# Four identity products behind each level's 32x32 products in the rounds of a bidirectional scan

## Chip, cores and metric

The kernel runs on one core of one Trainium2 chip, in one launch. The metric is the device time of that launch in microseconds (us). Three runs of the kernel before gave 1396.2 us in the median (1393.66 to 1397.52).

## What is computed

The reference is one inference step of a trunk layer, for 128 context tokens and 256 latent tokens (width 1024): adaLN conditioning, an input projection, a Mamba-2 scan and an RWKV-7 scan in parallel, both in two directions, an output projection, and a mixture of 32 experts. The part that matters here is the RWKV-7 scan:

```python
def wkv7_scan(r, w, k, v, kk, a, s0):
    """S <- S diag(w) - (S kk)(kk*a)^T + v k^T ; y = S r. Inputs (b,l,h,n); s0 (b,h,n_v,n_k)."""
    def step(s, inp):
        r_t, w_t, k_t, v_t, kk_t, a_t = inp
        sa = jnp.einsum('bhij,bhj->bhi', s, kk_t)
        s = s * w_t[:, :, None, :] - sa[..., None] * (kk_t * a_t)[:, :, None, :] + v_t[..., None] * k_t[:, :, None, :]
        return s, jnp.einsum('bhij,bhj->bhi', s, r_t)
```

Nothing of what is computed depends on the change: its products are read by nobody.

## The kernel before, in words

Everything is fp32. The three tiles of 128 tokens (one of context, two of latent tokens) stand side by side, T = 384 columns. The kernel goes through conditioning, input projection and Mamba scan, then through eight rounds of the RWKV scan, then through output projection, routing and experts. Each engine has its own instruction stream, written out by hand, and semaphores order them.

A **round** handles one pair of heads (of 16) for all tokens and both directions, by the chunked form of the scan: the 128 steps of a tile become matrix products, for which the inverse of a triangular 128x128 matrix is needed, for each of 12 units (2 heads x 2 directions x 3 tiles). The 12 units stand in three groups s = 0, 1, 2. `round_pe` (L567) is TensorE's part of a round and is written out eight times in the instruction stream (L1721 to L1725): one call alone, six in a Python loop, one last. In a round come, in this order:

- the small gram products of the three groups (`compact_grams`, L485 and L492), the first large gram pair (`gram_pair`, L513) and the MEAN product of the round before (L468);
- **four levels** (L584 to L600), which build the inverses of the twelve 32x32 diagonal blocks by doubling. In each level `blocks_32` (L525, products on L531) runs six times, three times for y = diag x and three times for z = xT y, each time 16 products of 32x32 that fill the array's diagonal. Between the halves ScalarE copies y out of PSUM (L754), and behind the second half VectorE merges z into x under a mask (L930) and transposes it (L933). The next level's first half of a group waits for the L930 of this group. Behind the second half TensorE gets other work of the round: `fill` (products that prepare the next round or finish the round before, L440, L445, L468) and `gram_pair` 1, 2 and 3 (L513, L521). In level 4 `gram_pair` 4 (L521) stands between the halves and nothing behind the second;
- the pair products (L544, L548), the V_T transposes (L450), the half inverses (L557, L563), the G_UP product (L453), and the two merging steps (L616, L624);
- right sides, states and outputs (L637 to L688) with the last fills (L457, L461).

`keep_warm` (L413) issues n products of the 128x128 identity with itself into a place in PSUM that nobody reads. It is used in 13 places outside the rounds, with 181 products in all, and nowhere inside a round. A product in fp32 has two records in the trace, each with a weight load of its own: L416 has 362 records.

The engines' streams of a round that face TensorE's are `round_act` (L747) and `round_dve` (L890). VectorE's has, between the merges of two levels, the masking of a gram pair (L902, L905, L911), the tail of the round before (L881 to L888) and the start of the next one (L840, L841, L844). L440 (KSQ, in level 1) waits for L841.

The code of the levels:

```python
            for l in range(1, 5):
                for s in range(3):
                    pe.wait_ge(x_ok, c * 15 + (3 * l - 3 + s + 1))
                    blocks_32(pe, s, 0, diag(s), xc[s]).then_inc(yl_ps, 1)
                if l == 4:
                    gram_pair(pe, c, arr, 4)
                for s in range(3):
                    pe.wait_ge(yl_ok, c * 12 + (3 * l - 3 + s + 1))
                    ...
                    blocks_32(pe, s, P, xcT[s], yc[s]).then_inc(zl_ps, 1)
```

Of the kernel before, what the change touches and what calls it, by code (L numbers as in the profile page):

```python
# [21 lines left out]
T = NTILE * P  # L22
GRID = 64
BLK = 512
# [78 lines left out]
def program(nc, a, out):  # L103
    ctx = ExitStack()
    with ctx:
# [6 lines left out]
        ps = ctx.enter_context(nc.psum_tensor("ps", [P, 8, 512], F32))  # L112
# [300 lines left out]
        def keep_warm(pe, place, n):  # L413

            for _ in range(n):
                pe.matmul(place, ident[:, :], ident[:, :], start=True, stop=True)  # L416
# [53 lines left out]
        def diag(s):  # L470
            return ax[s].rearrange("p h (d x) -> p h d x", d=2)[:, :, :, 0:32]
# [28 lines left out]
        def gram_pair(pe, c, arr, p):  # L500

            if p == 0:
                pe.wait_ge(inv_sb, c * 9 + 2)
            else:
                if p == 1:
                    pe.wait_ge(inv_sb, c * 9 + 3)
                pe.wait_ge(gram_rd, c * 10 + (2 * p - 1))
            if p < 3:
                for d in range(2):
                    j = TJ[p][d]  # L510
                    for h in range(2):
                        k = slice(64 * h, 64 * h + 64)
                        mm = pe.matmul(ps[:, gram_bank(p, h), 256 * d:256 * d + 256], kap[k, d, j, :],  # L513
                                       arr[k, d, j, :, :].rearrange("p a t -> p (a t)"), start=True, stop=True)
            else:
                for i, s in enumerate(((0, 1), (2,))[p - 3]):
                    for d in range(2):
                        j, o = TJ[s][d], P * (2 * i + d)
                        for h in range(2):
                            k = slice(64 * h, 64 * h + 64)  # L520
                            mm = pe.matmul(ps[:, gram_bank(p, h), o:o + P], be[k, d, j, :], arr[k, d, j, 1, :],  # L521
                                           start=True, stop=True)
            mm.then_inc(gram_ps, 1)

        def blocks_32(pe, s, o, lhs, rhs):  # L525

            for h in range(2):
                for d in range(2):
                    for q in range(4):
                        r, m = slice(32 * q, 32 * q + 32), o + 32 * (2 * h + d)  # L530
                        mm = pe.matmul(ps[r, 2 * s + 1, m:m + 32], lhs[r, h, d, :], rhs[r, h, d, :], start=True, stop=True,  # L531
                                       tile_position=(32 * q, 32 * q), skip_group_check=True)
            return mm
# [33 lines left out]
        def round_pe(pe, c, b, prev, nxt):  # L567
# [3 lines left out]
            def fill(*numbers):  # L571
                for n in numbers:
                    if n >= KSQ and nxt:
                        prep_pe(pe, c, n)
                    elif n < KSQ and prev:
                        tail_pe(pe, c, n, c - 1)
# [7 lines left out]
# [8 lines that stand above are left out]
                    if l > 1:  # L592
                        pe.wait_ge(xT_ok, c * 12 + (3 * l - 6 + s + 1))
                    blocks_32(pe, s, P, xcT[s], yc[s]).then_inc(zl_ps, 1)
                if l > 1:
                    fill(*{2: (W_UP, W_UP + 1), 3: (A_UP, A_UP + 1), 4: ()}[l])
                if l < 4:
                    gram_pair(pe, c, arr, l)
                if l == 1:
                    fill(VAR, KSQ)  # L600
# [876 lines left out]
        def _(pe):  # L1477
# [241 lines left out]
            pe.wait_ge(aux_dve, 2)  # L1719
            pe.sem_inc(aux_ps, 2)  # L1720
            round_pe(pe, 0, 0, False, True)  # L1721
            for i in range(3):
                round_pe(pe, i * 2 + 1, 1, True, True)
                round_pe(pe, i * 2 + 2, 0, True, True)
# [726 lines left out]
```

## Time and profile before

| | |
|---|---|
| median of three runs | 1396.2 us |
| lowest and highest | 1393.66 and 1397.52 us |
| profiled execution: time | 1387.72 us |
| profiled execution: span, first to last instruction | 1386.0 us |
| mean granted clock of TensorE | 0.922 |
| the eight rounds, in the span | from 484.7 to 892.5 us |

A granted clock of 1.0 means 2.4 GHz and 0.5 means 1.2 GHz; values between are means over a stretch. In the views, PE is TensorE's matmul side and PEld its weight loads, DVE is VectorE, ACT ScalarE, POOL GpSimd. "issue" as what ended a wait means that the profile shows no other engine and no data transfer for which the engine waited. All durations below come from the profiled execution; its own time is 8.5 us under the median of the three runs.

### The profile page before, as it was taken

How to read it: one execution, taken by the hardware profiler on the slowest of the kernel's cores; microseconds unless marked ns; L12 is line 12 of the kernel's file. 1: busy time of each engine (PE TensorE's matmuls, PEld its weight loads, DVE VectorE, ACT ScalarE, POOL GpSimd, SP SyncE). 2: the span in 40 equal slices, each digit the busy share in tenths (PEclk: the TensorE clock that was granted, in tenths of full speed). 3: DMA queues.
4: the chain of work that ended last, by engine and by line, in shares of the span. 5: the costliest groups of instructions: out<-in, count | busy, mean ns of one | idle time of the engine just before them, and what ended most of it. 6: DMA issues, size and time to landing. Idle time of an engine off the chain costs nothing.

```text
span 1386.0 us, 35887 instructions
## 1 busy us (share of the span) xinstructions
PE 1188.3 (86%) x15682; PEld 781.3 (56%) x15682; DVE 578.7 (42%) x1372; ACT 335.2 (24%) x698; POOL 137.8 (10%) x186
## 2 busy tenths in 40 slices
PE   6998999998767778988979978899999888988980
PEld 3554465555665666766757766645575445555540
DVE  1453014444787466566656655200451222121124
ACT  2121011111214544444435442300110000000002
POOL 5000000001320330320320220000000000000001
PEclk9999989999878889879889898899999999999995
DMA  9455551363200000000000001230488999999964
GB/s 340 139 212 213 182 182 62 120 113 54 52 0 1 6 4 9 9 9 5 10 8 5 9 4 64 101 143 0 139 297 292 367 369 369 369 368 366 360 251 154
DMA packets 139515, 199.62 MB, mean 144 GB/s; under 512 B 11892, under 2 KB 100215, under 8 KB 139383
## 3 DMA queue, kind: packets, MB, share of 16 engines
q1 hardware_dynamic: 135104, 184.87, 40.2%
q10 hardware_dynamic: 3415, 9.60, 1.7%
q0 software_dynamic: 864, 3.15, 0.7%
q8 instruction: 112, 1.84, 0.5%
q14 instruction: 20, 0.16, 0.0%
HBM read 181.87 MB, written 15.73 MB: 143 GB/s over the span
## 4 chain that ended last, share of the span: by engine, by line
PE 77%; DVE 9%; issue 7%; DMA 3%; ACT 3%; POOL 0%; DVEq 0%; POOLq 0%; SPq 0%; ACTq 0%
PE ps L1530 15%; PE ps L1151 9%; PE ps L1140 7%; PE ps L1755 6%; PE ps L1169 5%; PE ps L531 4%; PE ps L1573 3%; PE ps L563 2%; PE ps L513 2%; PE ps L416 1%; DVE misc L2206 1%; DMA ring_a<-in_w_in 1%; PE ps L637 1%; PE ps L521 1%; PE ps L1492 1%
## 5 line engine op out<-in xcount | busy, mean ns | idle before, releaser
L1530 PE MATMUL ps<-hT,ring_a 128*128 128x384 f32 x624 | 206.6, 492 | 2.5 <-DVE hT L2060 2.5
L1530 PEld LDWEIGHTS ps<-hT,ring_a 128*128 128x128 f32 x624 | 119.2, 192 | 85.7 <-issue 4.5
L531 PE MATMUL ps<-ring_a 32*32 32x32 f32 x6144 | 74.2, 199 | 38.3 <-issue 38.2
L1140 PEld LDWEIGHTS ps<-scratch,misc 128*128 128x128 f32 x864 | 97.8, 192 | 14.1 <-issue 14.1
L1140 PE MATMUL ps<-scratch,misc 128*128 128x128 f32 x864 | 101.2, 277 | 0.2 <-DVE scratch L1185 0.2
L531 PEld LDWEIGHTS ps<-ring_a 32*32 32x32 f32 x6144 | 66.2, 111 | 57.4 <-issue 51.2
L2138 DVE SCALAR_TENSOR_TENSOR um_a<-ps,mum,um_a 128x127 f32 (+3 forms) x162 | 67.3, 416 | 70.5 <-ACT um_a L1894 41.7
L1192 DVE COPY um_a<-ps 128x1024 f32<-128x1024 f32 x18 | 22.0, 1224 | 162.3 <-PE ps L1140 162.3
L1151 PE MATMUL ps<-ring_a,um_a 128*64 128x512 f32 x288 | 63.8, 595 | 12.6 <-DVE um_a L1192 12.6
L1151 PE MATMUL ps<-misc,um_a 128*64 128x512 f32 x144 | 63.8, 593 | 12.3 <-issue 10.9
L1208 ACT ACTIVATE um_a<-ps 128x256 f32<-128x256 f32 x18 | 6.9, 383 | 242.3 <-PE ps L1151 242.3
L1399 POOL TENSOR_TENSOR hT<-tri,la 128x512 f32<-128x512 f32 x24 | 24.7, 1058 | 357.9 <-PEq L1607 319.3
L1471 POOL DMA_INDIRECT um_a<-expert_rows,wdt x6 | 6.7, 1123 | 447.8 <-DMA expert_rows<-um_a 441.9
L1573 PE MATMUL ps<-ring_a,hT 128*128 128x512 f32 x96 | 45.6, 635 | 5.6 <-DMA ring_a<-in_w_in 5.6
L1151 PEld LDWEIGHTS ps<-ring_a,um_a 128*64 128x64 f32 x288 | 20.9, 137 | 49.2 <-issue 49.2
L1202 DVE COPY um_a<-ps 128x256 f32<-128x256 f32 x18 | 7.6, 424 | 98.2 <-PE ps L1160 98.2
L416 PEld LDWEIGHTS ps<-ident 128*128 128x128 f32 x362 | 45.0, 204 | 3.8 <-issue 3.5
L416 PE MATMUL ps<-ident 128*128 128x128 f32 x362 | 45.6, 286 | 1.6 <-DVE mixm L2259 1.6
L930 DVE COPY_PREDICATED ring_a<-lvl,ps 128x128 f32<-128x128 int32 x96 | 26.9, 280 | 40.1 <-PE ps L531 40.1
L1755 PE MATMUL ps<-ring_a,um_a 128*128 128x512 f32 x96 | 41.5, 592 | 0.0
L1894 ACT ACTIVATE um_a<-ps,mum 128x384 f32 x24 | 13.9, 580 | 109.4 <-PE ps L1530 109.4
L2206 DVE SCALAR_TENSOR_TENSOR misc<-misc,dt,ring_a 128x128 f32<-128x128 f32 x96 | 37.0, 456 | 7.4 <-ACT misc L1918 7.4
(417 smaller groups left out, 2053.6 us busy)
## 6 DMA issues: line engine op xcount, KB each, us to landing
ring_a<-in_w_ada SPq DMA_DIRECT2D x12, 2048.0 KB, 12.4
ring_a<-in_w_in SPq DMA_DIRECT2D x11, 2048.0 KB, 9.1
ring_a<-in_moe_w_gate SPq DMA_DIRECT2D x18, 1024.0 KB, 10.5
ring_a<-in_moe_w_up SPq DMA_DIRECT2D x18, 1024.0 KB, 11.9
ring_a<-in_moe_w_down SPq DMA_DIRECT2D x18, 1024.0 KB, 8.9
misc<-in_moe_w_gate SPq DMA_DIRECT2D x18, 512.0 KB, 8.8
misc<-in_moe_w_up SPq DMA_DIRECT2D x18, 512.0 KB, 9.9
um_a<-in_moe_w_down SPq DMA_DIRECT2D x9, 1024.0 KB, 9.2
```

The source lines that it names most:

```text
L416: pe.matmul(place, ident[:, :], ident[:, :], start=True, stop=True)
L513: mm = pe.matmul(ps[:, gram_bank(p, h), 256 * d:256 * d + 256], kap[k, d, j, :], arr[k, d, j, :, :].rearrange("p a t -> p (a t)"), start=T ...
L531: mm = pe.matmul(ps[r, 2 * s + 1, m:m + 32], lhs[r, h, d, :], rhs[r, h, d, :], start=True, stop=True, tile_position=(32 * q, 32 * q), skip ...
L563: mm = pe.matmul(ps[z, 2 * s + q % 2, o:o + 32], merge_of(s, d, h)[r], xcT[s][r, h, d, :], start=True, stop=True, tile_position=(32 * q, 6 ...
L1140: mm = pe.matmul(ps[:, k // 4, P * (k % 4):P * (k % 4) + P], h2[:, j, P * k:P * k + P], pick[:, j, :], start=(j == 0), stop=(j == NTILE - 1))
L1151: mm = pe.matmul(ps[h, 2 + b, :], xgT[:, b, k, h], gate_up_tile(b, x, k), start=(k == 0), stop=(k == KT - 1), tile_position=(0, CH * x), s ...
L1169: mm = pe.matmul(ps[h, 5 + c, :], hidT[:, b, k, h], wdn[b][x][:, k, BLK * c:BLK * c + BLK], start=(k == 0), stop=(k == 1), tile_position=( ...
L1530: mm = pe.matmul(ps[:, t % 4 if isinstance(t, int) else t, 0:T], slot(n)[:, k, P * c:P * c + P], hT[:, k, :], start=(k == 0), stop=(k == K ...
L1573: mm = pe.matmul(ps[:, i % 4, :], hT[:, k, P * j:P * j + P], slot(n)[:, k, :], start=(k == 0), stop=(k == KT - 1))
L1755: mm = pe.matmul(ps[:, 2 * j + c, :], src[:, P * j:P * j + P], w[:, k, BLK * c:BLK * c + BLK], start=(kk_ == 0), stop=(kk_ == 15))
L2138: step(dve.scalar_tensor_tensor(dst, src, mus(m), dst, ALU.mult, ALU.add), i)
L2206: ins = dve.scalar_tensor_tensor(seg[:, j, 4 * d + h, :], seg[:, j, 4 * d + h, :], dt[:, j, ds(grp * 8 + (16 * d + 4 * q + h), 1)], msc[:, ...
```

## The change

One line is added in `round_pe`. Behind the second half of every level, ahead of the fills and the gram pair, TensorE issues four identity products of 128x128 into columns 384 to 511 of PSUM bank 7 (T is 384, BLK is 512).

```diff
                         pe.wait_ge(xT_ok, c * 12 + (3 * l - 6 + s + 1))
                     blocks_32(pe, s, P, xcT[s], yc[s]).then_inc(zl_ps, 1)
+                keep_warm(pe, ps[:, 7, T:BLK], 4)
                 if l > 1:
                     fill(*{2: (W_UP, W_UP + 1), 3: (A_UP, A_UP + 1), 4: ()}[l])
                 if l < 4:
```

That is 4 products x 4 levels x 8 rounds = 128 products. No wait and no semaphore goes with them.

## Rows read from the trace of the kernel before

**Rows 1.** The page: busy time, share of the span and instructions of each engine.

```profile
PE 1188.3 (86%) x15682; PEld 781.3 (56%) x15682; DVE 578.7 (42%) x1372; ACT 335.2 (24%) x698; POOL 137.8 (10%) x186
```

**Rows 2.** Waits of TensorE in the rounds (485 to 890 us): total, times, longest.

```profile
PE ps L531 <- issue: 38.2, 27, 2.3
...
PE ps L440 <- DVE misc L841: 2.7, 5, 1.3
PE ps L445 <- issue: 2.2, 1, 2.2
...
PE ps L521 <- issue: 1.7, 1, 1.7
```

**Rows 3.** Timeline of TensorE, levels 2 to 4 of the fifth round: start, us, line.

```profile
699.64 2.18 PE L531 MATMUL ps<-ring_a 32*32 32x32 f32 x192
701.75 0.92 PE L445 MATMUL ps<-um_a,stw 64*128 64x384 f32 x4
...
704.27 1.37 PE L531 MATMUL ps<-ring_a 32*32 32x32 f32 x127 [0.41 <-issue]
707.71 0.59 PE L531 MATMUL ps<-ring_a 32*32 32x32 f32 x40 [2.07 <-issue]
708.23 0.92 PE L445 MATMUL ps<-um_a,stw 64*128 64x384 f32 x4
...
711.84 0.44 PE L531 MATMUL ps<-ring_a 32*32 32x32 f32 x29 [1.07 <-issue]
...
715.73 0.26 PE L531 MATMUL ps<-ring_a 32*32 32x32 f32 x6 [1.83 <-issue]
```

**Rows 4.** The DMA view of 700 to 716 us, in 40 slices of 0.4 us.

```profile
GB/s 0 0 0 0 41 0 0 0 0 0 0 0 0 41 0 0 0 0 0 0 0 0 41 0 0 0 0 0 0 0 0 0 0 41 0 0 0 0 0 0
...
q8 instruction: 4, 0.07, 1.8%
```

**Rows 5.** The DMA view of 485 to 890 us: packets, MB, share.

```profile
q8 instruction: 90, 1.47, 1.5%
```

**Rows 6.** Stretches: length, busy, granted clock (behind POOL); levels of each round, then all rounds.

```profile
484.72:511.00 26.28, 20.39 (x948) 15.82 (x946) 14.12 (x39) 12.99 (x25) 2.49 (x3) 0.87 0.02 4
533.94:562.44 28.50, 22.12 (x950) 16.52 (x950) 18.29 (x49) 11.30 (x25) 4.83 (x4) 0.88 0.02 5
586.19:611.22 25.03, 20.61 (x940) 15.29 (x943) 17.64 (x47) 11.30 (x25) 3.68 (x4) 0.92 0.02 4
636.60:663.38 26.78, 21.23 (x951) 16.78 (x950) 17.40 (x47) 11.30 (x25) 3.11 (x3) 0.87 0.02 4
687.69:715.79 28.10, 20.90 (x950) 15.37 (x950) 18.29 (x49) 11.30 (x25) 5.28 (x5) 0.94 0.02 4
739.58:764.50 24.92, 20.64 (x948) 15.51 (x950) 17.70 (x48) 11.30 (x25) 3.68 (x4) 0.92 0.02 4
789.85:814.51 24.66, 19.54 (x951) 14.88 (x950) 17.48 (x47) 11.30 (x25) 3.10 (x3) 1.00 0.02 5
839.28:867.61 28.33, 21.39 (x941) 16.51 (x940) 16.24 (x44) 5.64 (x17) 0.00 (x0) 0.76 0.15 59
484.72:892.50 407.78, 350.06 (x11481) 276.03 (x11480) 242.81 (x605) 176.83 (x441) 72.25 (x70) 0.86 0.04 12
```

**Rows 7.** Stretches of L557, L563 and L453, rounds 1 and 5.

```profile
513.36:518.29 4.93, 3.94 (x148) 2.88 (x146) 4.82 (x6) 2.96 (x10) 4.66 (x5) 1.00 0.03 7
...
717.71:724.26 6.55, 6.55 (x147) 4.77 (x146) 4.36 (x6) 3.24 (x10) 2.73 (x5) 0.50 0.01 3
```

**Rows 8.** The chain that ended last: the identity products at two other places.

```profile
21.50 3.58 PE ps L416 x32
...
985.65 5.36 PE ps L416 x48
```

**Rows 9.** Timeline of TensorE, the same gram pair in the eighth round at both clocks.

```profile
849.38 2.08 PE L513 MATMUL ps<-scratch,misc 64*128 64x256 f32 x8
...
854.88 1.13 PE L513 MATMUL ps<-scratch,misc 64*128 64x256 f32 x8
```

## Prediction

> **What bounds the kernel now.** The page's busy shares come first: TensorE is busy for 1188.3 us of 1386.0 us, VectorE for 42% [rows 1]. So TensorE sets the pace, and the question is what fills the 407.78 us of the eight rounds, in which it is busy for 350.06 us [rows 6]. The view of waits says what stands in the rest. In the levels TensorE hardly waits for another engine: five waits of L440 for VectorE's L841 are 2.7 us. It stands for "issue", 38.2 us ahead of L531, 2.2 ahead of L445 and 1.7 ahead of L521, 42.1 us in 29 waits [rows 2].
>
> The timeline shows what that is. The waits of the fifth round end at 704.27, 707.71, 711.84 and 715.73 us, 3.4 to 4.1 us apart, and between the first two stand exactly 127 records of matmuls, which ran in 1.37 us and then left the engine idle for 2.07 us [rows 3]. In the same stretch the queue "instruction" moved 4 packets, 0.07 MB, in the slices that begin at 701.6, 705.2, 708.8 and 713.2 us: one ahead of the end of each wait [rows 4]. Over the rounds there are 90 such packets [rows 5] for 11481 matmuls [rows 6], again one for 127 or 128. I read it so: TensorE's code comes in blocks that hold 127 pairs of weight load and matmul; a block is asked for when the one before it begins, and no block can begin sooner than about 3.6 us after the last one did. A block of 32x32 products alone runs in 1.4 us and waits for the rest.
>
> **The unit costs.** 32 records of identity products took 3.58 us, 48 took 5.36 us: 0.112 us a record, two records a product, 0.224 us a product at the high clock [rows 8]. The four of one level are 0.89 us. For the low clock (1.2 GHz) I take the ratio of the same gram pair at both, 2.08 and 1.13 us [rows 9]: 1.6 us a level.
>
> **The change, part by part.**
>
> *Work.* 128 products x 0.224 = 28.6 us on TensorE. It stands on the path: the fill and gram pair behind it are late by it, and so is VectorE's masking of that pair. VectorE's merges (L930, L933) need nothing of it. Ends: 28.6 us, or 51 us if all ran at the low clock. I take 28.6: most of the levels run at the high one.
>
> *What the waits for code hide.* A group of four products costs nothing as far as its block would have ended with a wait. Round five gives the share [rows 3]. Level 2 ends at 701.75 in a block that ends with 0.41 us of wait, so 0.41 us is hidden. Level 3 ends at 708.23 in one that ends with 1.07 us: all 0.89 us is hidden. Level 4 ends behind 715.73, at the start of a block that goes on into slower products and ends with no wait: nothing; its wait of 1.83 us came ahead of the group. Level 1 ends ahead of 699.64, in a block with gram pair and fill and no wait listed behind it: nothing. That is 1.30 of 3.57 us, 36%. Over 32 levels, 0.36 x 28.6 = 10.4 us hidden. Ends: none of it, and 20 us, if 22 of the 29 waits fell to blocks that hold a group; they are 1.45 us long in the mean, enough for one.
>
> *More code.* 256 records are 512 instructions, and at 127 pairs a block two blocks more in eight rounds. Each new one brings its share of waits: the eight level stretches have 7579 matmuls [rows 6], 60 blocks, and 42.1 us of waits [rows 2], 0.7 us a block. I take +1.4 us; ends 0 and 7.2 us (two whole blocks of 3.6). Since it is two blocks to a small fraction, code behind the rounds keeps its place in its blocks, and I cost it at 0.
>
> *Waits of other engines.* With 0.89 us more behind the products of level 1, L440 finds L841 done: 2.7 us saved [rows 2]; behind level 4 the first pair products find their merge done (0.3 us for all rounds is my guess; 0 at least). Together -3.0 us. PSUM bank 7 is read by ScalarE for the odd fills, in other columns or at other times; cost 0, hidden or not, since no wait goes with it. No DMA, and nothing on SP's or POOL's queue, is moved; a later round start moves stw's loads with it.
>
> *The clock.* The granted clock over the levels of the eight rounds is 0.87, 0.88, 0.92, 0.87, 0.94, 0.92, 1.00 and 0.76 [rows 6]. With two levels, 1.0 and 0.5, the low share is twice what is missing: 26.28 x 0.26 + 28.50 x 0.24 + 25.03 x 0.16 + 26.78 x 0.26 + 28.10 x 0.12 + 24.92 x 0.16 + 0 + 28.33 x 0.48 = 45.6 us. Over all rounds it is 407.78 x 0.28 = 114 us. What did the engine do before a fall? In the fifth round a wait for code of 1.83 us ends at 715.73 [rows 3], and the stretch from 717.71 us on is at 0.50 [rows 7]; in the eighth the clock changes between two gram pairs 5.5 us apart [rows 9]. Dense products behind the short ones give the clock something to stay up for. But they stand only at level ends, four in some 26 us, and the falls in the second half of a round (L557, L563) have at most the last of them ahead. I take a third of the levels' 45.6 us and a tenth of the other 68: 22 us that change from low to high. What is 1 us at the low clock worth? The stretch L557 to L453 took 6.55 us at 0.50 and 4.93 us at 1.00 [rows 7]: 0.25 us for each. In the levels, up to 0.46 for gram pairs [rows 9], less for the 32x32 products that wait for code anyway. At 0.28: -6.2 us. Ends: 0, and -25 us, if all of the levels' 45.6 us and half of the rest turned high at 0.31.
>
> **The sum.** 28.6 - 10.4 + 1.4 - 3.0 - 6.2 = +10.4 us. The profiled execution took 1387.7 us, so 1398.1 us for it; it lies 8.5 us (0.6%) under the median of the three runs. On the median of 1396.2 us the sum gives **1406.6 us**, 0.7% slower. A measurement of this kernel can tell about 0.3% from no change, 4.2 us.
>
> **Rivals.**
>
> *The clock wins (faster).* Place: the levels and the stretch L557 to L563 behind them. Each fall there comes when short products and waits for code leave the array idle; a group in each level could be enough to stop nearly all of them. Price: -20 us instead of -6.2, so -3 us; with 15 us hidden instead of 10.4, -8 us: 1388 us. It decides once clock gain and hiding together are over 27 us. For it: the seventh round has a clock of 1.00 in its levels and the shortest stretch, 24.66 us, the eighth has 0.76 and 28.33 us. Against it: the fifth has 0.94 and 28.10 us [rows 6], so the waits for code set the length more than the clock does. Chance 0.20.
>
> *A draw.* Hiding of 15 us and a clock gain of 10 us: 28.6 - 15 + 1.4 - 3 - 10 = +2 us, 1398 us. Chance 0.20.
>
> *Nothing is hidden.* If "issue" is a pause that comes whatever the code does (each of 29 waits keeps its length), the work is exposed in full: 28.6 + 1.4 - 3.0 - 3 (a small clock gain) = +24 us: 1420 us. For it: the profile only says "issue". Against it: the even spacing and the packets [rows 3, 4]. Chance 0.15. The Trainium skill, Runtime: NRT & Kernel Launch, section Instruction fetch mechanics, holds that code comes in 16 KiB blocks of 256 instructions, fetched ahead while the present page runs, at a cost that is mostly hidden. The trace agrees on the size (0.07 MB for 4 packets, 127 pairs) and speaks against the hiding, with 2.07 us of wait behind 1.37 us of work [rows 3, 4]; by that rule the time would come out near this rival's.
>
> *The change doesn't do what it says.* The products run, but the clock falls elsewhere in the level as often as before: 28.6 - 10.4 + 1.4 - 3 = +17 us, 1413 us. It is within the forecast's range and shares its chance.
>
> **How the numbers follow.** Forecast (with the last case) 0.45, draw 0.20, clock wins 0.20, nothing hidden 0.15. Slower by over 0.3%: 0.45 + 0.15, and about 0.02 of the draw: 0.62. Within 0.3%: 0.18. Faster by over 0.3%: 0.20. The forecast's own range is +5 to +17 us. For 8 in 10 the range takes in the draw, half of the case in which the clock wins and most of the one with nothing hidden: 1389 to 1420 us.
>
> **What would show it.** In the profile after: L416 with 618 records, the 256 new ones spaced 0.112 us; waits for "issue" in the levels down from 42.1 to some 33 us and still a block's length of at least 3.4 us apart where they follow each other; 92 instruction packets in the rounds in place of 90; L440's wait for L841 gone; the granted clock of the levels up, of the second half of a round hardly; the eight rounds at 418 us in place of 407.8, and nothing outside them changed. It is wrong if the level stretches get shorter, if the waits for code stay at 42 us (nothing hidden) or fall by over 20 us, or if the clock in the levels reaches 1.0 nearly everywhere.

## The result, and the profile after

Five runs of each kernel on one chip: 1405.26 us in the median with the change (1402.12 to 1405.94), 1396.2 us before (1393.66 to 1398.11). The ratio is 1.0062, 95% interval 1.0043 to 1.0080: **slower by 8.7 us, from 6.0 to 11.2 us**. Forecast were 10.4 us.

The page of the profiled execution of the changed kernel answers to [rows 1]:

```profile
span 1402.5 us, 36399 instructions
...
PE 1212.3 (86%) x15938; PEld 805.6 (57%) x15938; DVE 576.7 (41%) x1372; ACT 334.9 (24%) x698; POOL 140.9 (10%) x186
...
L531 PE MATMUL ps<-ring_a 32*32 32x32 f32 x6144 | 69.9, 195 | 35.4 <-issue 35.3
...
L416 PE MATMUL ps<-ident 128*128 128x128 f32 x618 | 90.3, 303 | 4.2 <-issue 2.6
```

L416 has 256 records more, 618 in place of 362. This execution's span is 16.5 us over that of before, more than the medians differ: 3.7 us of it lie ahead of the first round, where no code was changed (the rounds begin at 488.48 us in place of 484.77), and the profiled execution of before is itself 8.5 us under its median. The rounds are the part to compare, but a difference of a few us between two single executions can be chance. Their stretches, from the first L485 to the first L1756 (L1755 before): length, busy, and the granted clock behind POOL's.

```profile
488.48:911.12 422.64, 372.86 (x11743) 298.93 (x11744) 241.88 (x605) 178.49 (x443) 74.53 (x70) 0.91 0.05 13
```

The same stretch of before, measured to the same mark:

```profile
484.77:894.46 409.69, 351.48 (x11488) 276.88 (x11487) 243.07 (x605) 178.76 (x443) 72.20 (x70) 0.86 0.05 14
```

The rounds grew by 12.95 us and the clock over them rose from 0.86 to 0.91. Now the levels of each round after, from L485 to the first L544, with the sum over eight rounds (the sum's first number is the length); they answer to [rows 6], and the sum of before by the same marks stands behind them:

```profile
488.48:516.27 27.79, 22.06 (x979) 17.88 (x979) 15.45 (x43) 12.99 (x25) 4.84 (x4) 1.00 0.02 4
...
696.08:728.81 32.73, 26.37 (x983) 20.82 (x982) 18.90 (x51) 11.30 (x25) 5.15 (x5) 0.89 0.02 4
...
sum 236.75, PE 198.32 PEld 157.19 DVE 144.77 ACT 86.57 POOL 33.67; mean PE 24.79 PEld 19.65 DVE 18.10 ACT 10.82 POOL 4.21
```

```profile
sum 212.62, PE 166.61 PEld 127.02 DVE 137.06 ACT 86.45 POOL 26.51; mean PE 20.83 PEld 15.88 DVE 17.13 ACT 10.81 POOL 3.31
```

And the stretches **behind the levels**, from the first L544 to the right sides (L638; L637 before): the sum of before, then three rounds and the sum of after.

```profile
sum 91.25, PE 81.02 PEld 63.38 DVE 55.50 ACT 35.39 POOL 45.69; mean PE 10.13 PEld 7.92 DVE 6.94 ACT 4.42 POOL 5.71
```

```profile
568.10:579.35 11.25, 9.82 (x271) 7.37 (x270) 6.27 (x13) 4.56 (x14) 5.97 (x7) 0.70 0.07 18
622.06:629.78 7.72, 7.28 (x270) 5.77 (x269) 6.00 (x12) 4.41 (x14) 5.94 (x6) 1.00 0.08 20
...
728.81:739.79 10.98, 10.84 (x271) 8.41 (x270) 5.96 (x12) 4.56 (x14) 5.13 (x6) 0.55 0.07 20
...
sum 80.31, PE 70.93 PEld 55.54 DVE 46.49 ACT 34.99 POOL 40.87; mean PE 8.87 PEld 6.94 DVE 5.81 ACT 4.37 POOL 5.11
```

So the levels grew by 24.1 us (212.62 to 236.75), and the stretches behind them gave 10.9 us back. At a clock of 1.00 such a stretch takes 7.72 us, at 0.55 10.98 us. The low-clock time (twice the missing share of each stretch, as in the prediction) went from 45.6 to 33.7 us in the levels and from 65.9 to 37.6 us behind them: the larger part of the recovery stands where no product was added. The fall in the levels alone shows little, since single executions differ by more (a kernel below with nothing added in the levels has 64 us there).

TensorE's waits in the rounds after, which answer to [rows 2]:

```profile
PE ps L531 <- issue: 35.3, 23, 2.4
...
PE ps L416 <- issue: 2.6, 2, 1.4
...
PE ps L445 <- issue: 0.2, 1, 0.2
...
PE ps L440 <- DVE misc L842: 0.2, 1, 0.2
```

Waits for "issue" in the levels are 38.1 us (35.3 + 2.6 + 0.2) in 26 times, 42.1 before; L440's wait is 0.2 us in place of 2.7. The prediction counted the levels alone. Behind them TensorE of before waits for "issue" too, 9.6 us in 10 times (4.0 + 3.6 + 2.0), and hardly for level 4's merges (L930):

```profile
PE ps L563 <- issue: 4.0, 4, 1.3
PE ps L544 <- issue: 3.6, 4, 1.3
...
PE ps L557 <- issue: 2.0, 2, 1.2
...
PE ps L544 <- DVE ring_a L930: 0.9, 3, 0.3
```

In the rounds as a whole that makes 51.7 us in 39 waits before and 46.4 us after. The timeline of TensorE in the fifth round after, levels 1 to 4, shows how a group lies beside them:

```profile
704.08 0.31 PE L531 MATMUL ps<-ring_a 32*32 32x32 f32 x12 [2.36 <-issue]
704.32 1.86 PE L416 MATMUL ps<-ident 128*128 128x128 f32 x8
...
711.62 1.16 PE L416 MATMUL ps<-ident 128*128 128x128 f32 x8
...
718.24 0.97 PE L531 MATMUL ps<-ring_a 32*32 32x32 f32 x56 [2.33 <-issue]
719.14 2.08 PE L416 MATMUL ps<-ident 128*128 128x128 f32 x8
...
727.22 0.45 PE L531 MATMUL ps<-ring_a 32*32 32x32 f32 x30 [1.66 <-issue]
727.60 1.29 PE L416 MATMUL ps<-ident 128*128 128x128 f32 x8
```

Three of the four groups of this round come right behind a wait for code, too late to use it, and two of them run at a low clock (1.86 and 2.08 us for eight records in place of 1.16). This is the longest of the eight level stretches. A group at the high clock holds TensorE for 1.09 us, from its first record to the next product (711.62 to 712.71), where the prediction had 0.89. The 32 groups of this execution, read in the same way, hold it for 44.5 us, 2.6 us of which are waits for code inside a group: 41.9 us of work, where 28.6 were forecast.

### The profile page after: what moved, and what is told of

The parts are those of the page before. It is cut to its first block, busy times and chain, and to the rows that moved or that the text cites. A ratio compares the mean times of both kernels' runs of the same rounds, so it can differ in the third digit from the quotient of the medians.

```text
span 1402.5 us, 36399 instructions
## 1 busy us (share of the span) xinstructions
PE 1212.3 (86%) x15938; PEld 805.6 (57%) x15938; DVE 576.7 (41%) x1372; ACT 334.9 (24%) x698; POOL 140.9 (10%) x186
## 3 DMA queue, kind: packets, MB, share of 16 engines
q1 hardware_dynamic: 135104, 184.87, 39.8%
## 4 chain that ended last, share of the span: by engine, by line
PE 80%; DVE 7%; issue 6%; DMA 3%; ACT 3%; POOL 0%; DVEq 0%; POOLq 0%; SPq 0%; ACTq 0%
PE ps L1531 15%; PE ps L1152 9%; PE ps L1141 7%; PE ps L1756 6%; PE ps L531 5%; PE ps L1170 5%; PE ps L416 4%; PE ps L1574 3%; PE ps L513 2%; DVE misc L2207 1%; PE ps L563 1%; DMA ring_a<-in_w_in 1%; PE ps L638 1%; PE ps L445 1%; PE ps L1493 1%
## 5 line engine op out<-in xcount | busy, mean ns | idle before, releaser
L531 PE MATMUL ps<-ring_a 32*32 32x32 f32 x6144 | 69.9, 195 | 35.4 <-issue 35.3
L416 PE MATMUL ps<-ident 128*128 128x128 f32 x618 | 90.3, 303 | 4.2 <-issue 2.6
L531 PEld LDWEIGHTS ps<-ring_a 32*32 32x32 f32 x6144 | 62.5, 105 | 51.6 <-issue 45.2
L416 PEld LDWEIGHTS ps<-ident 128*128 128x128 f32 x618 | 82.0, 212 | 7.7 <-issue 5.8
L1152 PE MATMUL ps<-misc,um_a 128*64 128x512 f32 x144 | 63.8, 594 | 12.3 <-issue 10.9
L1574 PE MATMUL ps<-ring_a,hT 128*128 128x512 f32 x96 | 46.5, 645 | 7.0 <-DMA ring_a<-in_w_in 7.0
L903 DVE TENSOR_TENSOR ring_a<-ps,tri 128x512 f32<-128x512 f32 x48 | 30.6, 678 | 27.2 <-PE ps L513 27.2
L1756 PE MATMUL ps<-ring_a,um_a 128*128 128x512 f32 x96 | 41.5, 593 | 0.0
```

The lines of the kernel that those rows point to most:

```text
L903: ins = dve.tensor_tensor(gk[p][:, h].rearrange("p d a t -> p (d a t)"), src, tri[:, :, :].rearrange("p i t -> p (i t)"), ALU.mult)
L1152: mm = pe.matmul(ps[h, 2 + b, :], xgT[:, b, k, h], gate_up_tile(b, x, k), start=(k == 0), stop=(k == KT - 1), tile_position=(0, CH * x), s ...
L1574: mm = pe.matmul(ps[:, i % 4, :], hT[:, k, P * j:P * j + P], slot(n)[:, k, :], start=(k == 0), stop=(k == KT - 1))
L1756: mm = pe.matmul(ps[:, 2 * j + c, :], src[:, P * j:P * j + P], w[:, k, BLK * c:BLK * c + BLK], start=(kk_ == 0), stop=(kk_ == 15))
```

## Experiments

The names in the prediction's terms: **theory A** is that the levels run at the pace of TensorE's code blocks, that a group costs what the waits for code don't hide, and that dense products pay back through the clock. All kernels below are the kernel before with the edit shown. Ratios are to the kernel before on the same chip, in the same session. Lengths of stretches, low-clock times and waits are those of one profiled execution each; the times are of 6 or 12 executions, but for the kernel with half of the products, which ran once. The expectations take 0.22 us a product, so their "work" is too small in the same way as above (9.6 us in place of 7.1 for 32 products behind level 4).

### Where the groups stand: level 4 alone, levels 1 to 3 alone

```diff
+                if l == 4:
+                    keep_warm(pe, ps[:, 7, T:BLK], 4)
```

> The four products behind level 4 alone, 32 products in all (7.1 us of work). Theory A (a group in a level costs what the waits for code do not hide; the clock of the stretches behind level 4 is kept up by the group that stands just ahead of them): the stretches from the pair products to the right sides, 91.2 us in the eight rounds before and 80.3 us after the change, come to 80 to 84 us here too, the levels grow by 5 to 7 us, and the kernel is 1 to 5 us faster than before. Rival (the gain behind the levels comes from all four groups, or from where the code blocks happen to fall): those stretches stay at 88 to 93 us and the kernel is 3 to 7 us slower than before.

Measured: ratio 0.9964 (0.9940 to 0.9987), **5.0 us faster** than before. The levels are 220.98 us, 8.4 more than before, and the stretches behind them:

```profile
sum 79.98, PE 70.26 PEld 54.61 DVE 46.41 ACT 34.82 POOL 40.42; mean PE 8.78 PEld 6.83 DVE 5.80 ACT 4.35 POOL 5.05
```

The gain behind the levels (11.3 us) is all there with the last group alone. Theory A holds, the time at the end of its range, but the levels grew by more than the 7 us it allowed.

```diff
+                if l < 4:
+                    keep_warm(pe, ps[:, 7, T:BLK], 4)
```

> The four products behind levels 1, 2 and 3, none behind level 4: 96 products, 21.5 us of work. Theory A: the levels grow by 15 to 19 us, the stretches behind them stay near 91 us (87 or more), and the kernel is 12 to 18 us slower than before, slower than with all four groups. Rival (all groups share the clock gain): the stretches behind the levels fall to 82 to 86 us and the kernel is 5 to 9 us slower than before.

Measured: ratio 1.0146 (1.0116 to 1.0175), **20.4 us slower**. The levels come to 229.5 us (+16.9, inside theory A's 15 to 19), the stretches behind them to 92.1 us, no gain there:

```profile
sum 92.13, PE 77.52 PEld 59.75 DVE 55.56 ACT 34.88 POOL 52.34; mean PE 9.69 PEld 7.47 DVE 6.94 ACT 4.36 POOL 6.54
```

The time is over theory A's 18 us; its 24 groups hold TensorE for 29.9 us. The groups of levels 1 to 3 are the loss, that of level 4 the gain. In the profiled executions the two add up to the change (the rounds grow by 17.7 us and shrink by 4.9, together 12.9, against 12.95), in the times they don't: 20.4 - 5.0 = 15.4 us, where the change cost 8.7. The difference of 6.7 us is just over the 6 us that the three intervals together leave, so it may be noise or a part that only all four groups together give; it stays open.

### Code without work

Four products of 32x32 on the array's diagonal in place of the four of 128x128: the same number of instructions.

```diff
+                for q in range(4):
+                    r = slice(32 * q, 32 * q + 32)
+                    pe.matmul(ps[r, 7, T:T + 32], i32[r, :], i32[r, :], start=True, stop=True,
+                              tile_position=(32 * q, 32 * q), skip_group_check=True)
```

> In place of the four 128x128 products four of 32x32 on the diagonal: as many instructions (two code blocks more), but only 0.1 us of work a level. Theory A (waits for code, 0.7 us a block): the eight rounds grow by 1 to 7 us, the clock stays near 0.86 over the rounds, and 92 instruction packets are moved in them. Rival (code costs nothing, only the engine's time for a product does): the rounds grow by less than 1 us.

Measured: ratio 1.0052 (1.0029 to 1.0075), **7.3 us slower**; the rounds take 417.43 us, 7.7 more. The DMA view of its rounds has the packets, the view of waits what became of them (L597 is the new product):

```profile
q8 instruction: 92, 1.51, 1.5%
```

```profile
PE ps L531 <- issue: 39.8, 30, 2.6
PE ps L563 <- issue: 4.3, 3, 1.7
PE ps L597 <- issue: 4.1, 2, 2.6
PE ps L544 <- issue: 3.9, 3, 1.9
PE ps L548 <- issue: 2.8, 2, 1.8
...
PE ps L557 <- issue: 1.4, 1, 1.4
PE ps L445 <- issue: 1.4, 1, 1.4
PE ps L521 <- issue: 1.1, 1, 1.1
```

Two packets more, and 46.4 us of waits in the levels in place of 42.1 (39.8 + 4.1 + 1.4 + 1.1). Behind the levels it is 12.4 us in place of 9.6 (4.3 + 3.9 + 2.8 + 1.4). The two differences, 4.3 and 2.8 us, are nearly all of the 7.7 us. The whole change costs 8.7 us, and 7.3 us is what its instructions cost with next to no work in them.

Twice as many of the small products (`for q in (0, 1, 2, 3) * 2`):

> Eight products of 32x32 behind each level in place of four: four code blocks more than before (94 packets in the rounds), 0.2 us of work a level at most. Theory A (more code costs 3.6 us a block, since the levels run at the pace of their blocks): 12 to 16 us slower than before, twice what the kernel with four of them showed (7.3 us). Rival (that kernel's 7.3 us were an alignment of blocks that happened to be bad; a block costs its mean share of waits, 0.7 us, and the engine's few ns): 2 to 8 us slower.

Measured: ratio 1.0111 (1.0069 to 1.0153), **15.5 us slower**; rounds 426.9 us, 94 packets. Four blocks cost about twice what two do, 3.6 to 3.9 us each: theory A, not the rival. The small products' own time is in these numbers: at 11 ns a record (192 records in 2.18 us [rows 3]) an estimate of 2.8 us for 256 and 5.6 us for 512. How much of it stands on the path these runs don't separate.

### Less code: half of the 32x32 products

```diff
         def blocks_32(pe, s, o, lhs, rhs):
-            for h in range(2):
+            for h in range(1):
```

> blocks_32 runs for h = 0 alone: half of the 32x32 products of the levels are left out, and with them half of the inverses. 3072 records fewer, 13 ns each in the timeline: 38 us of work. Theory A (no block of 127 pairs takes less than 3.5 us): 24 instruction packets fewer in the rounds (66 in place of 90), and nearly every block of the levels now holds slower products, so the waits for issue in the levels fall from 42 us to under 12 and the level stretches from 213 us to 130 to 150 us, by far more than 38 us. Rival (issue is a pause of the sequencer that comes with products or with time): the waits stay at 20 to 40 us and the level stretches fall by 38 to 50 us, to 163 to 175 us.

Half of the products and of the inverses are left out. The expectation's 13 ns a record doesn't come out of the timeline: 127 records in 1.37 us and 192 in 2.18 us [rows 3] are some 11 ns, 34 us of work for 3072 records. Measured in one execution: the levels' sum, the packets of the rounds, and the waits.

```profile
sum 160.96, PE 129.62 PEld 90.84 DVE 132.79 ACT 80.57 POOL 17.81; mean PE 16.20 PEld 11.35 DVE 16.60 ACT 10.07 POOL 2.23
```

```profile
q8 instruction: 66, 1.08, 1.3%
```

```profile
PE ps L440 <- DVE misc L841: 7.6, 7, 1.2
PE ps L544 <- DVE ring_a L930: 7.2, 14, 0.9
PE ps L531 <- ACT ring_a L754: 7.1, 14, 1.4
PE ps L521 <- DVE ring_a L905: 4.3, 8, 0.6
PE ps L531 <- DVE ring_a L930: 2.6, 10, 0.7
PE ps L531 <- issue: 2.1, 2, 1.8
```

The 66 packets are those forecast, and the wait of L531 for issue falls from 38.2 us in 27 times to 2.1 us in 2: the pauses are TensorE waiting for code, and the rival that they come with time or with products is out. The trace of before says the same: each of the 39 waits for issue in its rounds ends 1.25 to 1.60 us after a packet of the instruction queue has landed. The length, 161 us, lies between the two forecasts, just under the rival's 163: under the code's pace stands a second one. With code out of the way TensorE waits 28.8 us for VectorE and ScalarE (7.6 + 7.2 + 7.1 + 4.3 + 2.6), which theory A had left out.

This kernel also says what the waits for code do to the clock. One round's levels and the stretch behind them:

```profile
530.99:550.96 19.97, 16.31 (x568) 11.38 (x567) 17.19 (x47) 10.57 (x25) 2.55 (x3) 1.00 0.02 4
```

```profile
550.96:562.26 11.30, 11.08 (x269) 8.45 (x269) 8.59 (x17) 4.56 (x14) 8.42 (x8) 0.57 0.08 21
```

With next to no waits for code the clock is 1.00 in the levels of six of the eight rounds, and behind them it falls all the same, to 0.50 to 0.83, 69 us of low-clock time in all. The fall behind the levels doesn't need a wait for code ahead of it.

### Is it alignment?

32 small products ahead of the first round, half a block of code:

```diff
+            for i in range(32):
+                r = slice(32 * (i % 4), 32 * (i % 4) + 32)
+                pe.matmul(ps[r, 7, T:T + 32], i32[r, :], i32[r, :], start=True, stop=True,
+                          tile_position=(r.start, r.start), skip_group_check=True)
             round_pe(pe, 0, 0, False, True)
```

> The kernel before with 32 products of 32x32 ahead of the first round (64 records, half a code block, 0.9 us of work at most): every block boundary in the rounds and behind them is moved by half a block, nothing else. Theory A (a round's length depends on where the boundaries fall, as the eight rounds of before differ by 3 us): the eight rounds come to 406 to 414 us in place of 409.7 and the kernel to within 5 us of before. It bounds what a change of alignment alone does. Rival (alignment decides, and the 7.3 us of the kernel with code alone are alignment): the time moves by over 6 us, up or down.

Measured: ratio 1.0017 (0.9995 to 1.0039), +2.4 us with a bound of 5.4; the rounds of the profiled execution are 414.9 us. This one shift of the block boundaries is worth a few us in one profile and at most 0.4% in time, so alignment is unlikely to be what set code without work and twice that, 7 and 15 us; other shifts weren't run. It is large enough to blur effects of 2 us. The execution also shows how far profiles differ: its low-clock time in the levels is 64 us (45.6 before) and 57 us behind them (65.9 before).

### Is it the clock?

The group behind level 4 alone, on one corner of the array:

```diff
+                if l == 4:
+                    for _ in range(4):
+                        pe.matmul(ps[0:32, 7, T:BLK], ident[0:32, 0:32], ident[0:32, :], start=True, stop=True,
+                                  tile_position=(0, 0), skip_group_check=True)
```

> Behind level 4 alone, the four products with a 32x32 corner of the array in place of all of it: 128 columns each as before, so the same instructions and about the same time (0.11 us a record), but a sixteenth of the array's cells in use. Theory A (what the group behind level 4 gives back is in part the clock of L557 to L563, and that needs the dense products): the low-clock time from the pair products to the right sides, 34.9 us with the dense group at level 4 and 65.6 us before, comes back to 50 to 70 us, those stretches to 85 to 89 us in place of 80.0, and the kernel is 0 to 5 us slower than before. Rival (the group gives back only the waits that it takes the place of, or an alignment of the code blocks): the same as with the dense group, 79 to 82 us there and 4 to 6 us faster than before.

Its records (line L597) stand 0.11 us apart in the timeline, as those of the dense group do:

```profile
516.54 0.27 PE L597 MATMUL ps<-ident 32*32 32x128 f32 x1
516.65 0.27 PE L597 MATMUL ps<-ident 32*32 32x128 f32 x1
```

Measured: ratio 1.0016 (0.9998 to 1.0035), where the dense group gave 0.9964. Behind the levels, two of the eight stretches and their sum:

```profile
567.20:579.04 11.84, 11.13 (x276) 8.90 (x273) 7.19 (x14) 4.56 (x14) 6.04 (x7) 0.57 0.07 21
616.56:629.42 12.86, 12.04 (x275) 9.39 (x272) 6.73 (x16) 4.56 (x14) 4.61 (x7) 0.50 0.07 20
...
sum 88.17, PE 79.74 PEld 63.27 DVE 52.42 ACT 34.60 POOL 44.69; mean PE 9.97 PEld 7.91 DVE 6.55 ACT 4.32 POOL 5.59
```

Same place and same number of instructions, and 8.2 us less given back (88.17 against 79.98). These lengths flatter the dense group: the small products run beside the pair products of the next stretch, as the starts of L597 (516.54 and 516.65) behind that of the first L544 (516.44) show, so the end of the group falls into the stretch. The levels and the stretches behind them together are 305.9 us against 301.0 with the dense group, a difference of 5.0 us. The clock is free of this. Low-clock time behind the levels is 55.5 us against 34.9, and over all 12 executions, from the first instruction to the last, the mean granted clock is 0.921, that of before (0.921), where the dense group has 0.931. So the clock needs the dense products, and without them the group gains nothing. Whether it is the cells in use that count, or that the dense group has the engine to itself for 1.09 us, this run doesn't tell.

The other 3.1 us (91.25 to 88.17) aren't explained. Low-clock time there is 10 us less than before, the waits for the merges of level 4 that a group could take the place of were 0.9 us in all, and executions of kernels with nothing behind level 4, or with small products there, differ by as much (91.2, 92.4 and 94.1 us before, with the shift and with code without work).

### How much, and where

> Two products behind level 4 in place of four, 3.6 us of work in all. Theory A (the dense work there holds the clock of L557 to L563 in proportion): low-clock time from the pair products to the right sides 45 to 60 us (65.6 before, 34.9 with four, 6.9 with eight), within 3 us of before, 2 to 5 us slower than with four. Rival (half the work does as well): 5 us faster than before, low-clock time 40 us or less.

(`keep_warm(..., 2)` behind level 4.) Measured: ratio 1.0017 (0.9993 to 1.0041), no gain. The low-clock time behind the levels of its profiled execution is 39 us, nearly as with four, and its rounds were 403.2 us: the profile says the rival, the times say theory A. The twelve executions settle it. The profiled one is the fastest of them (1384.3 us, the median is 1395.4) and has a clock of 0.928; their mean is 0.923, against 0.921 before and 0.931 with four. Two products hardly move the clock, and one profile was not enough to read it from. "In proportion" isn't shown either: half the work gave less than half of the clock's gain.

> Eight products behind level 4 in place of four: 14.3 us of work in all in place of 7.1. Theory A (the first four are paid back by the clock and by the wait for the merges, more of them find little left: some 20 us at the low clock there, worth 0.25 us each): the levels grow by a further 6 to 7 us, the stretches behind them fall by a further 0 to 4 us, and the kernel is within 4 us of before, slower than with four. Rival (the more dense work, the better the clock): as fast as with four or faster, 5 us or more under before.

(`keep_warm(..., 8)` behind level 4.) Measured: ratio 0.9960 (0.9937 to 0.9982), 5.6 us faster, the same as with four. The levels grew to 234.61 us, by 13.6 us over those with four, twice what theory A allowed; their own low-clock time rose to some 61 us in this execution, for which no run here has the cause (the last kernel below has the same code in its levels as the kernel with four products, and 61 us there too, where the latter has 40). The stretches behind fell to

```profile
sum 64.46, PE 58.29 PEld 46.19 DVE 43.43 ACT 33.79 POOL 34.26; mean PE 7.29 PEld 5.77 DVE 5.43 ACT 4.22 POOL 4.28
```

which is 15.5 us under those with four, where theory A had given 4 at most. On the time the rival is right: eight are as good as four. Theory A was wrong on both parts, by misses that nearly cancel.

Four products behind the pair products in place of behind level 4:

```diff
                 pair_products(pe, s)
+            keep_warm(pe, ps[:, 6, T:BLK], 4)
             fill(V_T)
```

> The four products one step later, behind the pair products and ahead of the V_T transposes, none in the levels: 7.1 us of work. Theory A (a group must stand ahead of the short products of a stretch, and where TensorE would wait for a merge it costs less): here it follows the short pair products, so the clock of L557 and L563 is kept about as well (low-clock time there 30 to 45 us), but nearly nothing of the work is hidden by the merges of level 4: within 4 us of before. Rival (what counts is that the group comes ahead of the pair products, before the clock falls): the low-clock time stays at 55 us or more and the kernel is 5 to 9 us slower.

Measured: ratio 0.9982 (0.9955 to 1.0008), not to be told from no change, as theory A said; low-clock time behind the levels 46.5 us, just over its range.

Both places, four products each:

> Four products behind level 4 and four behind the pair products, 14.3 us of work in all, the two places that each came out under before alone (5.0 and 2.5 us). Theory A (eight in a row already left only 6.9 us at the low clock there, so the place of the second four changes little): 2 to 8 us faster than before, low-clock time 5 to 20 us. Rival (the second four exposed in full, their gain already taken by the first): within 3 us of before.

Measured: ratio 0.9932 (0.9907 to 0.9958), **9.5 us faster than before**, past both theories' numbers and the lowest ratio here, though its interval overlaps with that of eight in a row. One stretch behind the levels and their sum:

```profile
570.50:579.61 9.11, 8.07 (x279) 6.49 (x278) 6.19 (x12) 4.27 (x14) 5.31 (x6) 1.00 0.04 11
...
sum 68.78, PE 63.61 PEld 51.68 DVE 45.18 ACT 33.38 POOL 36.95; mean PE 7.95 PEld 6.46 DVE 5.65 ACT 4.17 POOL 4.62
```

The clock is 1.00, or 0.99 once, in all eight of these stretches. They hold the second group's 8.0 us of work (0.99 us each) and are still 22.5 us shorter than before; the levels are 225.43 us, 12.8 more.

### The clock over all executions

Each execution has a mean granted clock over the whole kernel. Low-clock time is twice the missing share of its span, here as a mean over the executions.

| kernel | executions | mean clock | low-clock time, us | against before, us |
|---|---|---|---|---|
| before (three sessions) | 23, 35, 23 | 0.920, 0.921, 0.921 | 223, 222, 220 | |
| the change (all four levels) | 5 | 0.934 | 186 | about -36 |
| level 4 alone | 12 | 0.931 | 191 | -32 |
| levels 1 to 3 alone | 6 | 0.924 | 216 | -7 |
| code without work | 12 | 0.917 | 231 | +8 |
| twice the code without work | 6 | 0.919 | 227 | +7 |
| half a block ahead of the rounds | 12 | 0.919 | 225 | +4 |
| level 4, one corner | 12 | 0.921 | 220 | -2 |
| level 4, two products | 12 | 0.923 | 216 | -4 |
| level 4, eight products | 12 | 0.937 | 176 | -46 |
| behind the pair products | 12 | 0.930 | 195 | -27 |
| level 4 and pair products | 12 | 0.940 | 167 | -53 |

The differences have a standard error of 3 to 5 us; the executions of before that stand beside those of the change have no clock on record, so its -36 is against the other three sessions. Level 4's group brings nearly all of the clock's recovery, those of levels 1 to 3 little, and small products none.

## Why the prediction was right, step by step

The time (+8.7 us against +10.4), the sign and the pace of the code blocks were right. That the time came out this near is in part luck: the work and the cost of code were put too low and the clock's gain too low as well, and these misses nearly cancel.

*What bounds the levels* (the pace of code blocks): right, and shown by both directions, 66 packets and 2.1 us of L531's wait with half of the products, 3.6 to 3.9 us a block with more instructions. What it lacked is the 9.6 us of the same waits behind the levels, and the chain through VectorE and ScalarE just beneath.

*Work*, 28.6 us: **too small**, the 32 groups hold TensorE for 41.9 us in the profiled execution. The unit cost was taken from 32 and 48 records in a row (0.112 us each), and a group of eight costs 1.09 us to the next product, not 0.89; 19 of the 32 groups took just that. The others met the low clock in part or in full (up to 2.0 us) or held a wait for code.

*Hidden by waits for code*, 10.4 us: near. Against the kernel with the same number of instructions and no work, 46.4 us of waits in the levels became 38.1, so 8.3 us, and behind them 12.4 became 8.3. The reading of round five before [rows 3] gave the size but not the places: in round five after, three groups came just behind the wait. A share taken from one round is an estimate for eight, not a forecast of any one.

*More code*, +1.4 us: **too small**. Code without work cost 7.3 us (4.0 to 10.5), at the end of the stated range of 0 to 7.2. The term was mis-sized by the choice of a mean share of waits, 0.7 us for each new block. Where a stretch runs at the pace of its blocks, a new block brings its whole 3.6 us or near it, not the mean idle part of one: two packets more brought 7.1 us of waits.

*Waits of other engines*, -3.0 us: right. L440's fell by 2.5 us, and those for the merges of level 4, put at 0.3 us, were 0.9 us before and aren't listed after.

*The clock*, -6.2 us: **too small, and in the other place**. I had a third of the levels' low-clock time turning high and a tenth of the rest. Measured in one execution each: a quarter in the levels (45.6 to 33.7 us), which is within what single executions differ by, and 43% behind them (65.9 to 37.6 us). Over all executions the clock's gain of the change is 36 us, that of level 4's group alone 32. With this group on one corner instead of the whole array the kernel is 7 us slower (1.0016 against 0.9964) and the clock that of before. The prediction's argument "they have at most the last of them ahead" was the right observation with the wrong conclusion: the last one was enough.

The sum in its own terms, for the levels: work, code, hiding, waits and clock together came to +24.1 us, and behind them -10.9 us, +12.95 us with the rest of the rounds in the profiled execution. The forecast for that execution's rounds was +10.4. For the rounds as a whole, work (+41.9), waits for code (-5.3, from 51.7 to 46.4) and other waits (-3.4) make +33.2 us. The 20 us that are missing to +12.95 are the clock's, as far as the parts can be told apart: an estimate from this sum, not a measurement.

*The rivals.* "Nothing is hidden" is out by the waits with half of the products, and by the time (+24 us). "A draw" at +2 us is out by the interval, 6.0 to 11.2 us. "The clock wins" was the wrong kernel's case: something like it happens with the group of level 4 alone (-5.0 us). Here the waits for code are 42.1 us of TensorE's time in the levels, and two blocks more cost 7.3 us. The Trainium skill, in Runtime: NRT & Kernel Launch, section Instruction fetch mechanics, calls the cost of crossing from one block to the next mostly hidden, with which these runs disagree. They agree with its block size (0.016 MB a packet, 92 packets for 11743 pairs).

## What to carry to other kernels

Unused dense products paid here ahead of a stretch of short products that ran mostly at the low clock, and they cost most of their time where fills and gram pairs, which are dense already, came next: try each place alone, since one place at -5.0 us and three at +20.4 us looked like one change at +8.7. Look at the spacing of the instruction packets before adding anything to an unrolled stream of small products: where their spacing is the pace, instructions are the price, not the engine's time. Test a clock argument by shrinking the tile and leaving place, count and columns as they are, and read the clock from many executions: the one profile with two products told the opposite of the twelve.

## What was not expected

Code for TensorE arrives in packets that hold 127 pairs of weight load and matmul. In the rounds of before no two packets start less than 3.3 us apart, so a long stretch of 32x32 products, which run at some 11 ns a record inside a block, goes at no less than about 26 ns a record (an estimate, 3.3 us for 127). The trace shows what the 3.3 us are made of: behind a wait for code the next packet mostly starts some 1.2 us after the wait has ended (1.05 at the least), it takes 0.9 to 1.4 us, and the next wait ends 1.25 to 1.60 us after it has landed. With 32 products behind level 4 the stretches behind it had a sum of 80.0 us, with 64 in a row 64.5 us, and with 32 more behind the pair products 68.8 us, of which 8.0 us are the added products themselves: the clock held at 0.99 or more in all eight only in the last case.
